# Twenty-two groups of matmuls on zeros, placed at chosen addresses, at the head of a two-block transformer kernel

### What does this kernel compute?

```python
def rms_norm(x, g):
    xf = x.astype(jnp.float32)
    r = lax.rsqrt(jnp.mean(xf * xf, axis=-1, keepdims=True) + NORM_EPS)
    return (xf * r).astype(x.dtype) * g

def swiglu(u, w_in, w_out):
    a, b = jnp.split(u @ w_in, 2, axis=-1)
    return (jax.nn.silu(a) * b) @ w_out

def first_block(...):
    ...
        h = h + FFN_RES_WEIGHT * swiglu(rms_norm(h, ffn1_norm[i]), ffn1_w_in[i], ffn1_w_out[i])
    ...

def second_block(...):
    ...
        x = x + merged @ w_out[l]
        x = x + hier_moe(rmsnorm(x, ffn_norm[l]), ...)
    return x
```

### Which lines change?

A buffer `plain` of 128 x 4096 elements is cleared by VectorE. It shares its place with buffers that are used later. Between the 16 matmuls on zeros and the first transposes TensorE runs `turns_by_place`: groups of matmuls in turns of three, as `mm3` makes them (weights 0 with moving 0, weights 0 with moving 1, weights 1 with moving 0), whose moving operands are shifted by chosen numbers of elements. Twelve groups are nine matmuls of 512 columns and 24 of 256; four more have one single matmul between these two parts; six are 15 matmuls of 512 columns. Their results are used by nothing.

```diff
@@ -323,6 +323,8 @@
+        with ExitStack() as pa:
+            plain = sb_at(0, "plain", [P, 4096], F32R, pa)
         with ExitStack() as p1:
@@ -747,6 +749,27 @@
+        def turns(n, n_cols, w, x):
+
+            for j in range(n):
+                for k, (dw, dx) in enumerate(((w[0], x[0]), (w[0], x[1]), (w[1], x[0]))):
+                    pe.matmul(bank[3][:, 0:n_cols], plain[:, dw:dw + P], plain[:, dx:dx + n_cols], start=j == 0 and k < 1,
+                              stop=j == n - 1, skip_group_check=True)
+
+        def turns_by_place():
+            pe.wait_ge(*reach("plain_zeroed", 1))
+            W, X_ = 0, 1024
+            w2 = (W, W + 512)
+            for d1, d2 in ((48, 48), (28, 28), (4, 4), (48, 28), (28, 48), (48, 4), (4, 48), (4, 28), (28, 4), (8, 8), (16, 16), (36, 36)):
+                turns(3, 512, w2, (X_, X_ + 1024))
+                turns(8, T, w2, (X_ + d1, X_ + 1024 + d2))
+            for n in (8, 64, 128, 256):
+                turns(3, 512, w2, (X_, X_ + 1024))
+                pe.matmul(bank[2][:, 0:n], plain[:, 0:P], plain[:, X_:X_ + n], start=True, stop=True, skip_group_check=True)
+                turns(8, T, w2, (X_ + 48, X_ + 1024 + 48))
+            for d1, d2 in ((0, 16), (16, 0), (0, 28), (28, 0), (16, 16), (0, 48)):
+                turns(5, 512, w2, (X_ + d1, X_ + 1024 + d2))
@@ -1895,6 +1918,7 @@
             dve.memset(zero[:, :].bitcast(F32), 0.0).then_inc(S("zeroed"), 1)
+            dve.memset(plain[:, :].bitcast(F32), 0.0).then_inc(S("plain_zeroed"), 1)
             for t in range(NT):
                 dve_scaled("n1", t)
@@ -2486,6 +2510,7 @@
             pe.wait_ge(*reach("zeroed", 1))
             idle_turns(16, 3)
+            turns_by_place()
             pe.wait_ge(*reach("ld_ident", 16))
             pe_norm("n1")
             idle_turns(4, 3)
```

### What did one profiled run look like?

The page is one execution under the profiler, slowest core; times in us unless marked ns, Lnnn a source line. Parts: engine busy times, 40 slices in busy tenths (PEclk is TensorE's granted clock), DMA queues, the critical chain, the costliest instruction groups (busy, mean ns, idle before and its releaser), DMA issues.

```text
span 1341.9 us, 23084 instructions
## 1 busy us (share of the span) xinstructions
PE 1299.6 (97%) x9022; PEld 1187.8 (89%) x9022; DVE 941.5 (70%) x1369; ACT 768.5 (57%) x1153; POOL 211.9 (16%) x165
## 2 busy tenths in 40 slices
PE   9999999999999999998999899999999999999997
PEld 8999989889998999988999899989998788787876
DVE  6555575476566555566588885775766899999996
ACT  5333346575646333346656677436644777777774
POOL 1222220030001222220210352420002000202020
PEclk9999999999999999998999999999999999999999
DMA  8655544523344655643543344324455699999991
GB/s 314 215 190 188 188 161 144 186 97 113 122 154 148 213 188 188 188 155 126 170 158 126 127 157 140 114 95 157 157 180 199 232 383 376 339 375 346 364 340 39
DMA packets 73943, 263.44 MB, mean 196 GB/s; under 512 B 8320, under 2 KB 9600, under 8 KB 73728
## 3 DMA queue, kind: packets, MB, share of 16 engines
q1 hardware_dynamic: 72864, 260.39, 56.4%
q10 hardware_dynamic: 992, 1.86, 0.4%
HBM read 261.17 MB, written 1.05 MB: 195 GB/s over the span
## 4 chain that ended last, share of the span: by engine, by line
PE 69%; DVE 10%; ACT 4%; issue 2%; POOL 1%; DVEq 0%; ACTq 0%
PE bank L574 20%; PE bank L576 20%; PE bank L575 20%; DVE sb_wlo L531 3%; DVE sb_wlo L518 2%; PE bank L2807 1%; PE bank L2832 1%; ACT sb_Uh L649 1%; PE bank L666 1%; POOL sb_st L726 1%; PE bank L2889 1%; ACT sb_whi L502 1%; DVE sb_sgh L1293 0%; ACT sb_whi L526 0%; PE bank L2725 0%
## 5 line engine op out<-in xcount | busy, mean ns | idle before, releaser
L518 DVE TENSOR_TENSOR sb_wlo<-sb_raw,sb_whi 128x1024 fp32r<-128x1024 f32 (+2 forms) x304 | 384.4, 1309 | 162.6 <-ACT sb_whi L502 162.4
L502 ACT ACTIVATE sb_whi<-sb_raw 128x1024 fp32r<-128x1024 f32 (+3 forms) x308 | 302.2, 1032 | 221.3 <-PE bank L576 213.8
L574 PE MATMUL bank<-sb_Uh,sb_whi 128*128 128x256 f32 x1216 | 346.6, 285 | 7.3 <-DVE sb_wlo L518 5.0
L575 PE MATMUL bank<-sb_Ul,sb_whi 128*128 128x256 f32 x1216 | 341.5, 281 | 0.0
L576 PE MATMUL bank<-sb_Uh,sb_wlo 128*128 128x256 f32 x1216 | 341.5, 281 | 0.0
L574 PEld LDWEIGHTS bank<-sb_Uh,sb_whi 128*128 128x128 f32 x1216 | 230.2, 189 | 14.1 <-issue 6.0
L576 PEld LDWEIGHTS bank<-sb_Uh,sb_wlo 128*128 128x128 f32 x1216 | 233.1, 192 | 0.0
L575 PEld LDWEIGHTS bank<-sb_Ul,sb_whi 128*128 128x128 f32 x1216 | 230.4, 189 | 1.1 <-issue 0.2
L574 PE MATMUL bank<-sb_whi,sb_Uh 128*128 128x256 f32 (+3 forms) x560 | 159.9, 286 | 7.2 <-DVE sb_Ul L658 5.3
L575 PE MATMUL bank<-sb_wlo,sb_Uh 128*128 128x256 f32 (+3 forms) x560 | 157.2, 281 | 0.0
L576 PE MATMUL bank<-sb_whi,sb_Ul 128*128 128x256 f32 (+3 forms) x560 | 157.2, 281 | 0.0
(11 more groups left out here) (409 smaller groups left out, 2248.8 us busy)
## 6 DMA issues: line engine op xcount, KB each, us to landing
sb_raw<-in_slabs SPq DMA_DIRECT2D x162, 512.0 KB, 4.6
sb_raw<-in_ffn_in SPq DMA_DIRECT2D x88, 512.0 KB, 4.6
sb_raw<-in_moe_in SPq DMA_DIRECT2D x50, 512.0 KB, 5.5
sb_raw<-in_ffn_out SPq DMA_DIRECT2D x44, 512.0 KB, 3.9
sb_raw<-in_moe_out SPq DMA_DIRECT2D x26, 512.0 KB, 5.7
sb_deep_free<-in_moe_in SPq DMA_DIRECT2D x16, 512.0 KB, 5.8
sb_deep_uh<-in_moe_in SPq DMA_DIRECT2D x16, 512.0 KB, 5.2
sb_deep_ul<-in_moe_in SPq DMA_DIRECT2D x16, 512.0 KB, 5.9
```

The lines of the kernel that those rows point to most:

```text
L502: nc.scalar.activation(whi[:, i % NSLOT, c], raw[:, i % NSLOT, c], ACT.Copy).then_inc(S("hi_done"), 1)
L518: nc.vector.tensor_tensor(wlo[:, i % NSLOT, c], raw[:, i % NSLOT, c], whi[:, i % NSLOT, c].bitcast(F32), ALU.subtract).then_inc(S("lo_done ...
L574: pe.matmul(o, lh, rh, start=start, stop=False, skip_group_check=True)
L575: pe.matmul(o, lh, rl, start=False, stop=False, skip_group_check=True)
```

### How long did it take before?

| | |
|---|---|
| time, median of 2 runs | 1347.68 us (1346.58 to 1348.78) |
| the profiled execution | 1343.83 us, span 1341.9 us |
| TensorE matmuls (PE) | 1299.6 us busy, 97% of the span, 9022 of them |
| TensorE weight loads (PEld) | 1187.8 us, 89% |
| VectorE (DVE) | 941.5 us, 70% |
| ScalarE (ACT) | 768.5 us, 57% |
| GpSimd (POOL) | 211.9 us, 16% |
| mean granted TensorE clock | 0.99 |
| chain of waits that ended last | PE 69%, DVE 10%, ACT 4% |

### What did the forecast say?

TensorE, busy 97% of the span, was taken to bound the kernel. Terms of 53.2, 45.2 and 0.3 us made 98.7 us; less 0.7 us given back, +98.0 us gave 1445.7 us, range 1441.5 to 1452.5.

### What happened to the run time?

Run time went up by 7.4%.

The kernel with the change takes 1444.83 us (median of two runs, 1443.48 and 1446.17) against 1347.68 us: 97.15 us more. The ratio of these two medians is 1.0721; the comparison on record gives 1.0742 with a 95% interval of 1.0711 to 1.0774, which is 96 to 104 us more. The forecast was 1445.7 us.

The account below looks back on a forecast made before the run.

Parts of the forecast that it names:

- No wait hides the matmuls: At TensorE's head, the new groups stand between zero matmuls ending at 8.24 us and transposes starting at 8.07 us, without a gap.
- The clearing stays out of the way: On VectorE at the head, clearing 4096 columns takes at most 3.8 us, done by about 5.3 us, while VectorE is otherwise idle.
- The size of the sum: Added TensorE matmuls at the head: 53.2 us for 234 wide, 45.2 us for 384 narrow, 0.3 us for singles, together 98.7 us.
- Why the narrow ones stand at 0.118 us: Added 256-column matmuls at the head stand behind wide ones, so they start 0.1178 us apart, not 0.1133 us: 45.2 us.
- What is given back: After the added matmuls, 0.7 us taken off: about 0.2 us wait for the second tile, some tenths at the first slabs.
- The second half of this term: At the first slabs, some tenths of a microsecond are given back, as loads and splits run ahead meanwhile.
- The clock at the head: The first added matmuls may meet the head's slow clock, 0.42 us per 512 columns, for a microsecond or two.

Follow-up runs that it names:

- run 622: Not a run's label: in the changed kernel TensorE has 622 matmuls more than the kernel before (9022); the changed kernel takes 1444.83 us.

### Why was the prediction right, and where its reasons were not?

**The main cause.** The change makes TensorE, which is busy for 97% of the span and sets the end, run 622 more matmuls before its first useful work. They take 99.3 us back to back (from 7.07 to 106.40 us in the trace), no other engine works from 20 us on until they are over, and the first feed-forward matmul comes 97.83 us later than before; the kernel is 97.15 us slower. With only the clearing of the new buffer and none of the matmuls the kernel took 1346.21 us against 1345.78 us. With only the 256-column ones it took 1389.18 us, with only the 512-column ones 1398.34 us, and their delays of 44.6 and 52.05 us add up to 96.7 us. So the added time is TensorE's own, and neither a change of the loads nor of the buffers.

**No wait hides the matmuls: right.** Before, the transposes began at 8.07 us, before the last of 16 filling matmuls had ended at 8.24 us. There was no gap to take in anything.

**The clearing stays out of the way: right.** It was bounded at 3.8 us ending by 5.3 us; it took 3.47 us, started 0.8 us after the first one, and ended at 5.67 us, ahead of VectorE's next operation at 6.68 us.

**The size of the sum: right within a microsecond, term by term, and the last tenths by luck.** The forecast multiplied the counts by distances between starts read from the kernel before, 98.7 us in all. Counted to the start of the next matmul, 234 of 512 columns took 53.8 us (forecast 53.2), the 384 of 256 and the singles 45.6 us (45.5). The wide ones were undersized: the forecast took 0.2275 us from an undisturbed row of 24, and here they stood at 0.2298 us. The block as a whole was 0.6 us longer than forecast and began 1.0 us earlier than the transposes had, for which the forecast had no term.

**Why the narrow ones stand at 0.118 us: wrong reason, right number.** The forecast took 0.1178 us and not 0.1133 us because these stand behind wide ones, as the slower ones did in the kernel before. With no wide matmul among the added ones the first 288 still stood at 0.1175 us. With the wide ones there but every shift set to zero they stood at 0.1197 us. Nor do the kernel's own matmuls need wide ones ahead: 564 of 256 columns behind some of 128 stood at 0.1133 us in the kernel before and at 0.1178 us in the changed one, at the full clock. Blocks behind wide ones in both feed-forward layers did stand at 0.1178 us, so the rule fitted where it was read, and standing behind wide ones is not needed for the slower distance. The spacing goes with where the operands lie and with something left by what ran before. The choice was worth 384 x 0.0045 = 1.7 us here, too little to see in the time. What in the addresses does it, and what the remembered thing is, stays open.

**What is given back: 0.5 us, not 0.7, and only from the waits of the norm.** The delay is 98.32 us at the first transpose and 97.83 us at the first feed-forward matmul. The second half of this term, that the first slabs would be split ahead, did not come: the delay is still 97.84 us at 50 us and at 177 us of the program before. ScalarE and VectorE stop after half or one slab, because the first norm, which needs the transposes, stands next in their programs; VectorE waited 98.67 us there. Neither ran ahead past that wait, with 98 us of time for it.

**The clock at the head: not needed, and it helped.** The forecast allowed a microsecond or two of new matmuls at the slow clock of the head. None ran there: the filling matmuls of 512 columns started 0.427 us apart and then 0.23 us apart before the new ones began. The profile prints a granted clock of 1.00 for the head, so the lower clock is read there from the distance: in the stretches granted 1.2 GHz matmuls of 512 columns also stood at 0.427 us. The rise came earlier in the trace after (the 16 took 5.78 us, against 6.78 us before), which is the microsecond by which the block began earlier. With the clearing alone they took 6.24 us, so the place of the rise varies by itself.

**Behind the head: a term that the forecast did not have.** The delay grew from 97.83 us at the first feed-forward matmul to 101.8 us at the end. Of these 3.9 us, 3.1 us are spacing at the full clock, above all 564 matmuls of the kernel's own that stood 117.8 instead of 113.3 ns apart, and 0.8 us are falls of the clock to 1.2 GHz (31 us after, 24 us before) and waits. With TensorE's work as it was before, the clearing alone shows steps of that kind too, but ends 0.5 us ahead. With one trace of each kernel it is open how much of this the change causes. The medians of two runs each differ by 97.15 us, with an interval of 96 to 104 us, so the agreement of 1444.83 us with the forecast to within a microsecond is luck in part.

The Trainium skill, page "TensorE: Matmul & The Clock Gate", section "Wait — 56ns, not 53.3ns?", gives a warm start-to-start time of the columns at 2.4 GHz and about 2.5 ns more. By it the 618 would be an estimate of 384 x 0.1092 + 234 x 0.2158 = 92.4 us. The trace shows 99.1 us for them, with a weight load for each matmul and fp32 operands, so the measurement decides, and rows of the same kernel gave the better price. The same page says of the lower clock that N = 512 starts 426.7 ns apart; the trace, with 0.427 us at the head, agrees.

### What carries over to other kernels?

When work is added to the engine that is never idle, multiply the count by the distance between neighbours' starts in the same kernel, at the same form, and don't take the duration of one (281 ns here, where one cost 118). Then ask of each other engine what its program holds next: time granted to it is worth something only up to its first wait for the delayed engine, which here came after half a slab.

Reading two executions against each other at the same matmul, point by point, separates a delay that enters once (97.84 us, flat until 177 us) from what comes later (steps of 1 to 2 us in both directions). Before a later step is put down to the clock, compare the number of matmuls in equal stretches with the granted clock at 1.00: here 532 against 512 in 60 us, and most of the later drift was of this kind.

### What was not expected of the hardware?

Matmuls of one size do not start at one distance at the full clock. Those of 256 columns, in turns of two weights and two moving operands of fp32 with a weight load for each, stood from 113.3 to 123 ns apart, and those of 512 from 226.7 to 233 ns. With both moving operands 28 elements behind elements 1024 and 2048 of their buffer they stood at 114.9 ns, 48 elements behind at 117.8 ns, unshifted at 119.7 ns. In four groups at the same addresses, without wide ones among them, a single matmul of 8 or 64 columns ahead was followed by 0.121 us and one of 256 columns by 0.114 us. A cause is not shown.

The same matmuls of the kernel, on the same operands, stood at either of two distances, 113.3 or 117.8 ns, for hundreds in a row. From 951 to 1015 us of the program before it was 113.3 ns in both kernels without the added matmuls and 117.8 ns in all four with some of them; from 706 to 740 us it was 113.3 ns in the kernel before and in the one with the narrow ones alone, and 117.8 ns in the other four. One trace of each does not tell what sets it.

With wide ones ahead, the next matmul started 28 ns after a single matmul of 8 or of 64 columns and 57 ns after one of 128. With narrow ones ahead it was 25, 33 and 65 ns.
